# First two groups share q and f weights kept in the ring; first transposes on TensorE; x of tiles 5 to 8 in w_o's home

## The diff under test

- The q and f weights of all four heads are cast to four places of 2048 columns in the ring (`ringf`), and groups 0 and 1 both use them there. The ring proper begins with group 2 and the gates of group 0. The order of the casts differs.
- TensorE transposes the meta tokens' h, keys and decayed keys, and of the real tiles qkT of tiles 1 to 4, ktok of tiles 1 to 8 and ogT of tiles 1 to 4; ScalarE (VectorE for the meta keys) copies them out of PSUM. The DMA transposes of these are gone.
- x of tiles 5 to 8 goes to the buffer of w_o, whose cast waits until those tiles have been stored.
- The meta tokens' decays are computed for the four heads together, in buffers of their own.
- The lists of steps of all engines are ordered anew, also in the steady part and where the stages meet. Several semaphores are merged.

```diff
+NQP = 4
+NKP = 8
+NOP = 4
@@ home_of_x
-        k = gs(t)[1] if t <= 8 else gs(t)[1] % 2
+        k = t - 1 if t <= 8 else gs(t)[1] % 2
@@ home_in_ring
-    order = [("q", h, 0) for h in range(4)]
+    order = []
-    for g in range(NG + 1):
+    for g in range(1, NG + 1):
...
@@ cast_order
-    order = [("akv", k) for k in range(4)] + [("aq", k) for k in range(4)] + [("qf", 0), ("qf", 1)]
-    order += [("v", k) for k in range(4)] + [("qf", 2)] + [("hg", k) for k in range(4)] + [("qf", 3)]
+    order = [("akv", k) for k in range(4)] + [("qf", 0)] + [("aq", k) for k in range(4)] + [("qf", h) for h in (1, 2, 3)]
+    order += [("v", k) for k in range(4)] + [("hg", k) for k in range(4)]
@@ build
+    x0 += [wo[:, 2 * i:2 * i + 2, :].rearrange("p c n -> p (c n)").bitcast(F32) for i in range(4)]
+    ringf = ring[:].rearrange("p r n -> p (r n)")
@@ tensor
+        def mhT(b):
...
+            for c in range(8):
+                inst = e.matmul(ps[:, b, c * 16:(c + 1) * 16], hbf[0][M0:M1, c * 128:(c + 1) * 128], ident[M0:M1, M0:M1],
+                                start=True, stop=True)
+            inst.then_inc(S("pmk"), 1)
...
@@ qf
-            if g == 0:
+            if g < 2:
                 hold_casts(e, ("qf", h))
+                w = ringf[:, 2048 * h:2048 * h + 2048]
...
+        def qkp(t, b):
...
+            for c in range(5):
+                inst = e.matmul(pair(b)[:, c * 128:(c + 1) * 128], qkr[t % 2][:, c * 128:(c + 1) * 128], ident, start=True,
+                                stop=True)
+            inst.then_inc(S("qkp"), 1)
+        def kp(t, b):
...
+            for h in range(4):
+                inst = e.matmul(ps[:, b, h * 128:(h + 1) * 128], kd[g % 2][:, s, h, :], ident, start=True, stop=True)
+            inst.then_inc(S("kp"), 1)
+        def ogp(t, b):
...
@@ tensor's list where the stages meet
+        br(1, 15, 0); br(2, 15, 6); product(0, 0, 0); product(0, 0, 1); product(0, 0, 2); product(0, 0, 3)
+        gate(3, 15, 6); br(3, 15, 6); gate(4, 15, 6); br(4, 15, 6); gate(5, 15, 6); br(5, 15, 6); gate(6, 15, 6)
+        br(6, 15, 6); gate(7, 15, 6); br(7, 15, 6); product(0, 0, 4); product(0, 0, 5); product(0, 0, 6)
+        product(1, 0, 0); product(1, 0, 1); product(1, 0, 2); product(1, 0, 3); product(1, 0, 4); product(1, 0, 5)
+        product(1, 0, 6); wout(61, 2); wout(62, 0); wout(63, 2); wout(64, 0)
@@ scalar
+        def kc(t, b):
...
+            e.copy(out=ktok[t % 2][:].rearrange("p h t -> p (h t)"), in_=ps[:, b, :])._wait_ge(S("kp"), t).then_inc(
+                S("kc"), 1)
@@ cast, kind "o"
+                if new(e, "hs4", 64):
+                    e.wait_ge(S("hs4"), 64)
+                if new(e, "hbf", 9):
+                    e.wait_ge(S("hbf"), 9)
                 a, b = wo[:, k, :], w_o[:, k * 1024:(k + 1) * 1024]
@@ sync's list, first lines
-        ld_x(1); ld_const(); ld_meta(); ld_small(); ld_x(2); ld_x(3); ld_x(4); tr_m(); ld_bh(0); st_h(1); st_low()
-        tr_mk(); ld_rt(1); ld_bh(1); st_qf(0); st_h(2); st_qf(1); st_h(3); ld_x(5); st_h(4); ld_rt(2); ld_bh(2)
+        ld_x(1); ld_const(); ld_meta(); ld_small(); ld_x(2); ld_x(3); ld_x(4); ld_x(5); ld_x(6); ld_x(7); ld_x(8)
+        ld_bh(0); st_h(1); st_qf(0); st_low(); ld_rt(1); st_h(2); st_h(3); ld_x(9); ld_bh(1); st_h(4); ld_x(10)
```

More of the change, by code:

```diff
@@ L204, in build @@
     snk = m12
-    kdm = A_sb[0]
-    ident = thG[0][:, 0:128]
+    mth, mln, mei = (wst[:, i, 0:64] for i in range(3))
+    kdm = wso[0][:, 0, 0:64]
+    ident = wso[1][:, 0, :]
     x0 = [xA[0][:], xA[1][:], ogT[1][:].rearrange("p h t -> p (h t)").bitcast(F32),
           aoT[1][:].rearrange("p h t -> p (h t)").bitcast(F32)]
+    x0 += [wo[:, 2 * i:2 * i + 2, :].rearrange("p c n -> p (c n)").bitcast(F32) for i in range(4)]
+    ringf = ring[:].rearrange("p r n -> p (r n)")
     place[0] = shared_end
@@ L286, in hTp @@
             bank(e, b + 1, "hTc", t)
-            if new(e, "pid", 2):
-                e.wait_ge(S("pid"), 2)
+            if new(e, "fw", 2):
+                e.wait_ge(S("fw"), 2)
             if new(e, "hbf", t + 1):
@@ L319, in mkv, with mkp @@
             hold_casts(e, *[("akv", k) for k in range(4)])
-            if new(e, "mT", 16):
-                e.wait_ge(S("mT"), 16)
+            if new(e, "ma", 6):
+                e.wait_ge(S("ma"), 6)
             for c in range(8):
                 inst = e.matmul(ps[M0:M1, b, 0:256], hTm[:, c, :], wakv[:, c, :], start=c == 0, stop=c == 7)
-            inst.then_inc(S("pm"), 1)
+            inst.then_inc(S("pmk"), 1)
+        def mkp(b):
+            bank(e, b, "mr", 2)
+            if new(e, "fw", 2):
+                e.wait_ge(S("fw"), 2)
+            if new(e, "mr", 1):
+                e.wait_ge(S("mr"), 1)
+            e.matmul(ps[:, b, 0:16], qkr[0][M0:M1, 0:128], ident[M0:M1, M0:M1], start=True, stop=True).then_inc(S("pmk"), 1)
         def fm(h, b):
[L327 to L330, removed]
+            bank(e, b, "ma", h + 7)
+            if new(e, "ma", 6):
+                e.wait_ge(S("ma"), 6)
             hold_casts(e, ("qf", h))
-            w = ring[:, r, 0:2048]
+            w = ringf[:, 2048 * h:2048 * h + 2048]
             for c in range(8):
@@ L335, in fm, with mkd @@
                                 stop=c == 7)
-            inst.then_inc(S("pm"), 1)
+            inst.then_inc(S("pmf"), 1)
+        def mkd(b):
+            bank(e, b, "ma", 13)
+            if new(e, "fw", 2):
+                e.wait_ge(S("fw"), 2)
+            if new(e, "md", 12):
+                e.wait_ge(S("md"), 12)
+            for h in range(4):
+                inst = e.matmul(ps[M0:M1, b, h * 128:(h + 1) * 128], kdm[:, h * 16:(h + 1) * 16], ident, start=True, stop=True)
+            inst.then_inc(S("pms"), 1)
         def qf(h, g, b):
-            r, n, _ = RING_AT[("q", h, g)]
             bank(e, b, "q2", 4 * g + h + 1)
@@ L356, in mv_ @@
         def mv_(b):
-            bank(e, b, "ma", 13)
-            if new(e, "mT", 16):
-                e.wait_ge(S("mT"), 16)
+            bank(e, b, "ma", 14)
+            if new(e, "ma", 6):
+                e.wait_ge(S("ma"), 6)
             hold_casts(e, *[("v", k) for k in range(4)])
@@ L428, in st @@
             inst.then_inc(S("st"), 1)
+        def qkp(t, b):
+            bank(e, b, "qkc", t)
+            bank(e, b + 1, "qkc", t)
+            if new(e, "fw", 2):
+                e.wait_ge(S("fw"), 2)
+            if new(e, "ropeC", t):
+                e.wait_ge(S("ropeC"), t)
+            for c in range(5):
[3 more added lines that the diff above has]
+        def kp(t, b):
+            g, s = gs(t)
+            bank(e, b, "kc", t)
+            if new(e, "fw", 2):
+                e.wait_ge(S("fw"), 2)
+            if new(e, "kd", 4 * (g + 1)):
+                e.wait_ge(S("kd"), 4 * (g + 1))
+            for h in range(4):
+                inst = e.matmul(ps[:, b, h * 128:(h + 1) * 128], kd[g % 2][:, s, h, :], ident, start=True, stop=True)
+            inst.then_inc(S("kp"), 1)
+        def ogp(t, b):
+            bank(e, b, "ogc", t)
+            if new(e, "fw", 2):
+                e.wait_ge(S("fw"), 2)
+            if new(e, "og", t):
+                e.wait_ge(S("og"), t)
+            for h in range(4):
+                inst = e.matmul(ps[:, b, h * 128:(h + 1) * 128], og[:, h * 128:(h + 1) * 128], ident, start=True, stop=True)
+            inst.then_inc(S("ogp"), 1)
         def query(g, k, h):
@@ L433, in hold_qkT @@
         def hold_qkT(t):
-            if new(e, "qk%d" % (t % 2), 16 * ((t + 1) // 2)):
-                e.wait_ge(S("qk%d" % (t % 2)), 16 * ((t + 1) // 2))
+            if t <= NQP:
+                if new(e, "qkc", t):
+                    e.wait_ge(S("qkc"), t)
+            else:
+                if new(e, "qk%d" % (t % 2), 16 * ((t - NQP + 1) // 2)):
+                    e.wait_ge(S("qk%d" % (t % 2)), 16 * ((t - NQP + 1) // 2))
         def fx(t, b):
@@ L472, in pv @@
             bank(e, b, "ao", t)
-            bank(e, b + 1, "rdn", t)
-            if new(e, "ds", 4):
-                e.wait_ge(S("ds"), 4)
+            bank(e, b + 1, "rdn", 2 * t - 1)
+            if new(e, "md", 4):
+                e.wait_ge(S("md"), 4)
             if new(e, "va", t):
@@ L517, in br @@
             bank(e, b + 1, "merge", 8 * g + c + 1)
[L518 to L521, removed]
+            if new(e, "ring%d" % r, 16 * n):
+                e.wait_ge(S("ring%d" % r), 16 * n)
+            if 4 * g < NOP:
+                if new(e, "ogc", min(4 * g + 4, NOP)):
+                    e.wait_ge(S("ogc"), min(4 * g + 4, NOP))
+            if 4 * g + 4 > NOP:
+                if new(e, "ogT", 16 * (4 * g + 4 - NOP)):
+                    e.wait_ge(S("ogT"), 16 * (4 * g + 4 - NOP))
             if new(e, "ao", 4 * (g + 1)):
@@ L602, in tensor @@
[L602 to L606, removed]
@@ L622, in tensor @@
[L622 to L631, removed]
-            qf(3, g + 2, 2); fy(4 * g + 8, 4); wout(4 * g + 4, 0); gate(0, g + 1, 6); pv(4 * g + 8, 4)
```

(164 more changed lines are left out.)

1717 lines of the change are left out of this document (951 added, 766 removed), and 14 rows, old and new, of the table OVER.

## The computation

```python
h = layer_norm(concat([meta, x]), ln_emb_g, ln_emb_b)
proj = h @ w_in                       # hq, hf, hi, hg, aq, ak, av, gates
y_hg  = hgrn2_mixer(hq, hf, hi, hg)  @ w_branch_hg    # gated linear recurrence, chunks of 128
y_att = swa_sink_attention(aq, ak, av, sinks) @ w_branch_attn  # window 128, meta keys seen by all
g_hg, g_att = split(sigmoid(gates))
h = layer_norm(ALPHA * h + (g_hg * y_hg + g_att * y_att) @ w_out)
a, u = split(h @ w_ffn_in)            # 2 x 2816
h = layer_norm(ALPHA * h + (silu(a) * u) @ w_ffn_out)
```

## Baseline

| | |
|---|---|
| median of 3 executions | 3577.08 us (3564.9 to 3578.41) |
| profiled execution | 3579.38 us |
| its span, slowest core (5) | 3577.5 us |
| spans of the 8 cores | 3539.6 to 3577.5 us |
| TensorE busy (PE) | 3406.8 us, 95% |
| VectorE (DVE), ScalarE (ACT), GpSimd (POOL) busy | 2377.5, 1715.7, 1736.5 us |
| DMA | 706.24 MB, mean 197 GB/s |

### One profiled run, no edit

One profiled execution on the slowest core, in us unless ns is written; L12 is line 12 of the kernel. 1 busy time (PEld: TensorE's weight loads), 2 busy tenths in 40 slices (PEclk: granted clock), 3 DMA queues, 4 the chain that ended last, 5 costly groups with the idle time before them and its releaser, 6 DMA issues.

```text
span 3577.5 us, 54669 instructions; the slowest of 8 cores (3539.6 to 3577.5 us)
## 1 busy us (share of the span) xinstructions
PE 3406.8 (95%) x17328; PEld 1575.8 (44%) x17328; DVE 2377.5 (66%) x3589; ACT 1715.7 (48%) x2811; POOL 1736.5 (49%) x1707
## 2 busy tenths in 40 slices
PE   4789999999999999999879999999999999999999
PEld 2344444444444444444334444444444444444444
DVE  6765656676666767645656775857768586765555
ACT  5755766667676666666534233241422414233140
POOL 4534455565555555323436365462645636354261
PEclk8899999999999999999989999999999999999999
DMA  9989978889888787755997775858668585755442
GB/s 213 202 175 201 222 195 208 214 208 233 208 212 200 209 217 210 200 137 160 265 266 221 209 219 177 239 163 216 205 187 240 156 243 173 201 177 164 133 140 77
DMA packets 461018, 706.24 MB, mean 197 GB/s; under 512 B 272978, under 2 KB 305378, under 8 KB 460036
## 3 DMA queue, kind: packets, MB, share of 16 engines
q1 hardware_dynamic: 431780, 644.54, 62.7%
q0 software_dynamic: 28960, 58.21, 10.6%
HBM read 515.53 MB, written 168.56 MB: 191 GB/s over the span
## 4 chain that ended last, share of the span: by engine, by line
PE 80%; DMA 8%; issue 4%; DVE 3%; SPq 2%; POOL 2%; ACT 1%; DVEq 0%; POOLq 0%; ACTq 0%
PE ps L572 26%; PE ps L594 14%; PE ps L510 11%; PE ps L527 6%; PE ps L539 5%; PE ps L352 5%; PE ps L396 5%; PE ps L311 3%; PE ps L313 1%; DMA y_out<-zb 1%; DMA h_scr<-h 1%; DMA xA<-x 1%; DMA h<-h_scr 1%; DMA ring<-wgb_bf 1%; PE ps L493 1%
## 5 line engine op out<-in xcount | busy, mean ns | idle before, releaser
L572 PE MATMUL ps<-sA,wr 128*128 128x512 bf16 x3520 | 793.2, 380 | 0.0
L594 PE MATMUL ps<-wfo,gT 128*128 128x512 bf16 x2816 | 609.1, 379 | 0.0
L572 PEld LDWEIGHTS ps<-sA,wr 128*128 128x128 bf16 x3520 | 345.9, 98 | 419.8 <-issue 8.2
L510 PE MATMUL ps<-hT,ring 128*128 128x512 bf16 x2048 | 467.5, 382 | 16.8 <-DMA ring<-wgb_bf 14.4
L594 PEld LDWEIGHTS ps<-wfo,gT 128*128 128x128 bf16 x2816 | 275.4, 98 | 332.4
L997 ACT COPY tA<-ps 128x512 f32<-128x512 f32 x176 | 103.2, 586 | 613.5 <-PE ps L572 611.2
L572 PE MATMUL ps<-hA,wr 128*128 128x512 bf16 x1408 | 341.7, 386 | 40.9 <-DVE gT L1552 27.1
L1907 POOL TENSOR_TENSOR tA<-tA,tC 128x512 f32<-128x512 f32 x176 | 226.9, 1289 | 243.4 <-ACT tC L1005 243.4
L510 PEld LDWEIGHTS ps<-hT,ring 128*128 128x128 bf16 x2048 | 199.2, 98 | 254.6 <-issue 28.9
L1925 POOL TENSOR_TENSOR gT<-tC,tB 128x512 bf16<-128x512 f32 x176 | 240.9, 1369 | 141.2 <-ACT tC L1019 141.0
L736 ACT ACT_TABLE_LOAD x232 | 297.7, 1283 | 5.1 <-PEq L81 1.1
(11 more groups left out here) (199 smaller groups left out, 5788.9 us busy)
## 6 DMA issues: line engine op xcount, KB each, us to landing
wr<-wfi_bf SPq DMA_DIRECT2D x352, 448.0 KB, 4.7
ring<-wgb_bf SPq DMA_DIRECT2D x128, 768.0 KB, 5.8
h<-h_scr SPq DMA_DIRECT2D x64, 512.0 KB, 6.5
h<-r_scr POOLq DMA_DIRECT2D x64, 512.0 KB, 9.1
h_scr<-h SPq DMA_DIRECT2D x64, 512.0 KB, 5.5
hr<-h_scr SPq DMA_DIRECT2D x64, 512.0 KB, 5.9
y_out<-zb SPq DMA_DIRECT2D x64, 512.0 KB, 5.5
xA<-x SPq DMA_DIRECT2D x60, 512.0 KB, 6.2
```

What stands on the lines that cost most here:

```text
L510: inst = e.matmul(ps[:, b + k, :], ring[:, r, kc * 256 + k * 128:kc * 256 + (k + 1) * 128], hT[g % 3][:, kc, :], start=kc == 0, stop=kc == 7)
L572: inst = e.matmul(ps[:, b + at, :], wr[n % NW][:, c // 2, c % 2, m, :], src[:, c0 + c, :], start=k < 4 and c == 0, stop=c == 3, skip_group ...
L594: inst = e.matmul(ps[:, b + n, :], gT[j][:, h * 512 + s * 128:h * 512 + (s + 1) * 128], wfo[:, j, n * 512:(n + 1) * 512], start=j == 0, st ...
```

## Forecast, written ahead of the run

The prediction took the start to be bound by DMA bytes and transfer latency, and TensorE to bound the rest. 15 + 12 - 4 = 23 us less, plus a few from a better clock, gave 3552 us, range 3516 to 3584.

## Timing with the edit

New time over old: 0.9963, so close to no change.

The changed kernel took 3560.95 us (median of 20 runs), the kernel before 3576.67 us beside it. The ratio is 0.9963 with a 95% interval of 0.9952 to 0.9973: some 13 us less, 0.4%. The profiled execution took 3559.64 us; its slowest core's span is 3558.1 us.

The account below looks back on a forecast made before the run.

Parts of the forecast that it names:

- within 0.5%: Whole kernel: the changed time stays within 0.5% of the time before; chance 0.28.
- the one to which it gave 0.6: Whole kernel: the change makes it faster by over 0.5%; chance 0.6.
- 15 us from 4.3 MB fewer bytes: Start: weight reload (2.1 MB) and 16 DMA transposes (2.2 MB) removed, some 21 us of DMA time, 15 counted.
- 12 us of latency: Start: TensorE's waits for meta h (27.5 us), q and f reload (8.5), part of qkT (8.9) go; 12 us added.
- 4 us for the 81 new matmuls and their evictions: Start: about 81 added matmuls cost some 5 us, half in gaps, plus 16 ScalarE evictions; 4 us subtracted.
- The meeting of the stages, "even": Change of stages: products fill TensorE's 18.4 us gate-weight wait, but five gates and merges run serially; taken as even.
- The strongest way to end slower: Serial gate and merge stalls plus delayed weight casts eat the gain and 20 us more: 3597 us; slower: chance 0.12.
- The five pairs: Change of stages: five serial gate and merge pairs through banks 6 and 7 each stall about 4 us.
- the early x: Start: x of tiles 5 to 8, loaded early, delays the first group's weight casts by 2 MB or 10 us.
- A few more from a better clock: A better clock saves a few us beyond the 23 us sum; no exact size given.

## Looking back

### Why the prediction came out in its range, and which step failed

The prediction was 3552 us, 25 less than before; the change brought 13 us (ratio 0.9963, 0.9952 to 0.9973). Direction and range held. The size was off by half: a gain of 0.4% is the outcome "within 0.5%", to which the prediction gave 0.28, and not the one to which it gave 0.6. That the start and the steady groups together brought 25 us, as much as the whole forecast, is in part luck: two of its terms did not act as it says.

**Main cause of the outcome.** The start finishes the first group 17.7 us earlier (median of the cores, 255.7 instead of 273.4 us) and the steady groups add some 7 us, but the new order of instructions in the feed-forward blocks costs some 4 us in each of blocks 1 to 5 and gives about as much back as the start gained. With only that order put back, the changed kernel's cores took 3531.7 us on average, 18.6 us less than the kernel before on the same chip (3550.3) and 16 less than the changed kernel as it is (3547.5, on another occasion). Of that, 13 us are a single wait of TensorE, for the `gT` with which VectorE frees a PSUM bank: 26.9 us with the new lists, 13.7 with the old ones (cores 4 to 7).

- **The step that failed: there was no term for the feed-forward blocks.** The prediction summed the start and the meeting of the stages and left the blocks, nearly half of the time, at nothing, without a reason. The reordered lists were in the diff; their effect is 15 to 18 us, as large as the gain of the start.
- **15 us from 4.3 MB fewer bytes.** For the half that is the reload of the second group's weights, the sign is right: 2.1 MB of extra copies in the changed kernel, ahead of the third group's weights, put group 0's end back by 12.0 us, and 6.2 to 8.7 us of that remained at the end. But the wait that shows it came about through the list of transfers: SyncE took 22.20 us instead of 5.47 to issue the eight stores behind them, and a small load behind those came 16.7 us late. The half with the transposes doesn't act by bytes at all in the runs: put back on DMA with all else new, at places in the list that I chose, they cost 42 us at a DMA share that fell to 0.71; put on TensorE with all else old, also at places that I chose, they cost 25 us. If they pay, then with an order of lists that was made for them; no run shows their share of the gain.
- **12 us of latency.** The largest of the waits named, 27.5 us for the meta tokens' h, was worth nothing. TensorE now waits 19.6 us for the first h, and the product that needed the meta tokens' h starts at 31.7 us instead of 27.8, since it waits for a copy in ScalarE's list. With the meta tokens' h transposed by DMA again it starts at 31.4 us, and the first group ends at the same time (255.4 and 255.7 us). The wait of 8.5 us for the reload is gone, and 6.7 us for the input of the transpose stand in place of 8.9 us for its result.
- **4 us for the 81 new matmuls and their evictions.** Not measured by itself. The start as a whole was forecast at 23 us and measured 17.7.
- **The meeting of the stages, "even".** The 18.4 us that the prediction took for TensorE's wait is the length of the transfer in the chain; TensorE's wait for gate weights was 13.1 us. It is gone, and 12.7 us of waits of the five serial gate and merge pairs and 10.3 us for `ogT` stand in its place. The lead fell from 24.6 us to 12.7 over the last group and was back at 21.1 by the end of block 0: a loss of 3.5 us, near enough to even, though by two large movements and not by none.
- **The strongest way to end slower** had two parts, and both came, smaller or without their cost. The five pairs stalled 2.5 us each instead of 4. The last weight cast of the first group landed 12.6 us later (91.0 instead of 78.4 us; no run tells whether the early x did it), but those of q and f, now cast earlier, 26 us sooner, and the first merge came 31 us sooner. Its sum was also wrong: five stalls of 4 us and 10 us of delay are 30 us, 7 more than the gain of 23, which is 3584 us and not 3597.
- **"A few more from a better clock".** The granted clock between 50 and 100 us rose from 0.74 to 0.86, and between 150 and 200 us from 0.83 to 0.93, on core 5; it is part of the 17.7 us. In the blocks it went the other way: behind a stall of 3.08 us, 28 matmuls took 8.1 us instead of 6.4.

The measured 13 us are more than the mean core gained (3 to 7 us), since the kernel's time is its slowest core's and the cores stood 23 us apart on average instead of 30. The two profiled executions, with 19 and 38 us, overstate this. In the one before, the slowest core had waited 22.4 us for `gT`, the other cores 10.4 to 18.8; after, all waited 24 to 30. Whether the smaller spread has one cause is open.

Open too: how the 17.7 us divide between fewer bytes, the new order of the casts (q and f weights in at 52.4 instead of 78.4 us) and the new order of the start. No run had only one of them. And of the four lists of the blocks, which one costs the 16 us: with SyncE's alone put back the cores took 89 us more, which shows only that it can't be changed by itself.

### What to carry to other kernels

Where every engine runs a fixed list, a diff is all lists that it reorders, also in stages whose work is unchanged: compare the same landmark at the end of each stage in both traces before crediting any part. Where one list or one kind of work was moved alone here, it cost time (89, 42 and 25 us) instead of giving a share of the gain, so such a run prices the pair of work and place, not the work. And a wait removed is worth only the distance to the next one at the same place: look at when the waiting instruction starts, not at its wait. 27.5 us of waiting here was worth nothing.

### What the runs showed of the hardware

- The order of SyncE's list of transfers weighed more than its bytes. With its old order against the new compute lists in the feed-forward blocks, the kernel's cores took 89 us more, without one byte or matmul more; 2.1 MB of additional copies cost 6 to 9 us.
- Issuing a transfer can itself take long. Behind four copies of 512 KB, eight stores of 128 KB took SyncE 22.20 us to issue; without the copies 5.47 us.
- A stall of 3.08 us cost TensorE 1.7 us more behind it: once matmuls ran again the granted clock fell to 0.50 (1.2 instead of 2.4 GHz) between 2070 and 2072 us, and 8 and 20 matmuls took 2.74 and 5.35 us instead of 1.89 and 4.48. Behind a stall of 1.60 us the same groups took 1.89 and 4.48 us. The Trainium skill, page "TensorE: Matmul & The Clock Gate", section "What's actually happening", says that the throttled state is the default and that activity releases it; this trace agrees in that the clock was back at 1.00 while the matmuls went on.
- Cores of one chip that run the same program ended 22 to 35 us apart with the kernel before (five executions) and 12 to 33 us apart with the changed one (16).
